# Expert blocks of 32 rows instead of 64, with both expert products in four column groups of the array

### What is the reference?

```python
def _hier_moe(h, w_group, b_group, w_expert, b_expert, w1, w3, w2):
    ...
    pg = softmax(xt @ w_group + b_group)                 # 4 groups, top 1
    el = (xt @ w_expert + b_expert).reshape(N, 4, 8)     # 8 experts in the group, top 2
    gate = g_val[:, None] * e_val / sum(e_val)
    ...
    def expert_block(args):
        xblk, e = args
        return (silu(xblk @ w1[e]) * (xblk @ w3[e])) @ w2[e]
    ...                                                  # w1, w3: 1024 x 512, w2: 512 x 1024 per expert
    y = zeros((N, D)).at[buf_tok].add(yb * buf_w[:, None])

for l in range(2):
    x = x + mixer_l(rmsnorm(x, norm_mix[l]))
    x = x + _hier_moe(rmsnorm(x, norm_ffn[l]), ...)
out = rmsnorm(x, norm_final)
```

### What does the change do?

A block holds 32 rows instead of 64, so the router's thresholds, tables and index tiles change size (NTHR = 15 thresholds instead of 7, NBLK = 64 blocks at most instead of 48). In the first product the four pairs (w1 or w3, half of the hidden width) stand in the four column groups of the array and write one bank of PSUM; the second product writes four quarters of the output width into four groups of partitions. The hidden width is no longer worked in two halves: there is one Silu, one product, one pair of transposes and one copy a block. The row transposes of the next block now stand directly behind the first product. A block's result is copied as 128 x 256 and goes out in four stores of 32 KB instead of two of 128 KB.

```diff
-SLOT = 64
+SLOT = 32
+NTHR = T // SLOT - 1
...
-        hh2 = mw.take("hh2", [P, FH])
-        hh = hh2[0:SLOT, :]
-        sgate = mw.take("sgate", [P, FH])
-        hT = mw.take("hT", [P, FK, SLOT])
-        ysb = mw.take("ysb", [P, 512])
+        hh2 = mw.take("hh2", [P, HH])
+        hh = hh2[0:2 * SLOT, :]
+        sgate = mw.take("sgate", [P, HH])
+        hT = mw.take("hT", [P, 2, 2, SLOT])
+        ysb = mw.take("ysb", [P, 256])
...
-                    sp.wait_ge(s_g1[l], done * 2)
+                    sp.wait_ge(s_g1[l], done)
...
-                def hidden_transposes(c):
-
-                    bank = B[(2, 5)[c]]
-                    pe.transpose(bank[:, 0:P], hh2[:, 2 * c * P:2 * c * P + P], ident)
-                    return pe.transpose(bank[:, SLOT:2 * SLOT], hh[:, (2 * c + 1) * P:(2 * c + 2) * P], ident[0:SLOT, 0:SLOT])
+                def hidden_transposes():
+
+                    pe.transpose(B[2][:, 0:P], hh2[:, 0:P], ident)
+                    return pe.transpose(B[2][:, 2 * SLOT:4 * SLOT], hh[:, P:2 * P], ident[0:2 * SLOT, 0:2 * SLOT])
...
-                        for c in range(2):
-                            for k in range(KD):
-                                for j in range(2):
-                                    last = pe.matmul(B[(1, 4)[c]][j * SLOT:j * SLOT + SLOT, 0:HH], xT[:, k, :],
+                        for k in range(KD):
+                            for j in range(2):
+                                for c in range(2):
+                                    q = 2 * j + c
+                                    last = pe.matmul(B[1][q * SLOT:q * SLOT + SLOT, 0:HH], xT[:, k, :],
                                                      W13[s][:, j, k, c * HH:c * HH + HH], start=k == 0, stop=k == KD - 1)
-                            last.then_inc(s_g1[l], 1)
-                        for c in range(2):
-                            pe.wait_ge(s_h[l], 2 * b + c + 1)
-                            hidden_transposes(c).then_inc(s_htr[l], 1)
-                            if c == 0:
-                                pe.wait_ge(s_xg[l], 16 * b + 32)
-                                row_transposes().then_inc(s_xtr[l], 1)
-                                pe.wait_ge(s_w2[l][s], 16 * use)
-                                pe.wait_ge(s_yev[l], b + 1)
-                            pe.wait_ge(s_hT[l], 2 * b + c + 1)
-                            for k in range(2 * c, 2 * c + 2):
-                                for j in range(2):
-                                    last = pe.matmul(B[3][j * SLOT:j * SLOT + SLOT, :], hT[:, k, :], W2[s][:, k, j * 512:j * 512 + 512],
-                                                     start=k == 0, stop=k == FK - 1)
+                        last.then_inc(s_g1[l], 1)
+                        pe.wait_ge(s_xg[l], 16 * b + 32)
+                        row_transposes().then_inc(s_xtr[l], 1)
+                        pe.wait_ge(s_h[l], b + 1)
+                        hidden_transposes().then_inc(s_htr[l], 1)
+                        pe.wait_ge(s_w2[l][s], 16 * use)
+                        pe.wait_ge(s_yev[l], b + 1)
+                        pe.wait_ge(s_hT[l], b + 1)
+                        for k in range(FK):
+                            for m in range(4):
+                                last = pe.matmul(B[3][m * SLOT:m * SLOT + SLOT, 0:256], hT[:, k % 2, k // 2, :], W2[s][:, k, m * 256:m * 256 + 256],
+                                                 start=k == 0, stop=k == FK - 1)
                         last.then_inc(s_g2[l], 1)
...
-                    for c in range(2):
-                        act.wait_ge(s_g1[l], 2 * b + c + 1)
-                        act.activation(sgate[SLOT:P, c * HH:c * HH + HH], B[(1, 4)[c]][0:SLOT, 0:HH], ACT.Silu).then_inc(s_sg[l], 1)
-                    for c in range(2):
-                        act.wait_ge(s_htr[l], 2 * b + c + 1)
-                        act.activation(hT[:, 2 * c:2 * c + 2, :].rearrange("p k s -> p (k s)"), B[(2, 5)[c]][:, 0:2 * SLOT], ACT.Copy
-                                       ).then_inc(s_hT[l], 1)
+                    act.wait_ge(s_g1[l], b + 1)
+                    act.activation(sgate[2 * SLOT:P, :], B[1][0:2 * SLOT, 0:HH], ACT.Silu).then_inc(s_sg[l], 1)
+                    act.wait_ge(s_htr[l], b + 1)
+                    act.activation(hT[:, :, :, :].rearrange("p a c s -> p (a c s)"), B[2][:, 0:4 * SLOT], ACT.Copy).then_inc(s_hT[l], 1)
                     act.wait_ge(s_g2[l], b + 1)
-                    act.wait_ge(s_yst[l], 32 * b + 1)
-                    act.activation(ysb[:, :], B[3][:, :], ACT.Copy).then_inc(s_yev[l], 1)
+                    act.wait_ge(s_yst[l], 64 * b + 1)
+                    act.activation(ysb[:, :], B[3][:, 0:256], ACT.Copy).then_inc(s_yev[l], 1)
                     act.wait_ge(s_yev[l], b + 2)
-                    for j in range(2):
-                        act.dma_start(y[bass.ds(b, 1), :, j * 512:j * 512 + 512].rearrange("b s n -> (b s) n"),
-                                      ysb[j * SLOT:j * SLOT + SLOT, :]).then_inc(s_yst[l], 16)
+                    for m in range(4):
+                        act.dma_start(y[bass.ds(b, 1), :, m * 256:m * 256 + 256].rearrange("b s n -> (b s) n"),
+                                      ysb[m * SLOT:m * SLOT + SLOT, :]).then_inc(s_yst[l], 16)
...
-                    dve.tensor_tensor(xT[:, :, :], B[0][:, :].rearrange("p (k s) -> p k s", k=KD), gain, ALU.mult).then_inc(s_xT[l], 1)
+                    dve.tensor_tensor(xT[:, :, :], B[0][:, 0:KD * SLOT].rearrange("p (k s) -> p k s", k=KD), gain, ALU.mult).then_inc(s_xT[l], 1)
 
                 dve.wait_ge(s_xtr[l], 1)
                 rows()
                 with dve.Fori(0, tot) as b:
-                    for c in range(2):
-                        dve.wait_ge(s_sg[l], 2 * b + c + 1)
-                        dve.tensor_tensor(hh[:, c * HH:c * HH + HH].rearrange("q (a p) -> q a p", a=2),
-                                          B[(1, 4)[c]][SLOT:P, 0:HH].rearrange("q (p a) -> q a p", a=2),
-                                          sgate[SLOT:P, c * HH:c * HH + HH].rearrange("q (p a) -> q a p", a=2), ALU.mult
-                                          ).then_inc(s_h[l], 1)
+                    dve.wait_ge(s_sg[l], b + 1)
+                    dve.tensor_tensor(hh[:, :].rearrange("q (a p) -> q a p", a=2), B[1][2 * SLOT:P, 0:HH].rearrange("q (p a) -> q a p", a=2),
+                                      sgate[2 * SLOT:P, :].rearrange("q (p a) -> q a p", a=2), ALU.mult).then_inc(s_h[l], 1)
                     dve.wait_ge(s_xtr[l], b + 2)
                     rows()
...
-                pool.wait_ge(s_yst[l], 32 * tot + 1)
+                pool.wait_ge(s_yst[l], 64 * tot + 1)
```

More of the change, by code:

```diff
@@ L36 @@
 for _n, _w in (("ident", P), ("blk64", P), ("mean128", P), ("tri", P), ("ones", P), ("triexp", NE + 1),
-               ("thr", 7), ("iota", SLOT), ("dia32", 32), ("tok", TT), ("eps6", 1), ("eps5", 1),
+               ("thr", NTHR), ("iota", NBLK + 1), ("dia32", 32), ("tok", TT), ("eps6", 1), ("eps5", 1),
                ("ropec", TT * HD), ("ropes", TT * HD)):
@@ L215, in build @@
         blkI = keep2.take("blkI", [1, NE + 1], I32)
-        nbk = keep2.take("nbk", [NE, 16])
+        nbk = keep2.take("nbk", [NE, NTHR + 3])
         nbb = keep2.take("nbb", [NE, P], BF16)
-        thrm = keep2.take("thrm", [P, 8, 7])
+        thrm = keep2.take("thrm", [P, 8, NTHR])
         BB = ctx.enter_context(nc.psum_tensor("bank", [P, 8, 512], F32))
@@ L1254, in router @@
                 link(dve.tensor_copy(nbk[:, 0:1], B[3][0:NE, 0:1]))
[L1255 to L1258, removed]
+                link(dve.tensor_tensor(nbk[:, 1:1 + NTHR], nbk[:, 0:1].broadcast_to([NE, NTHR]), cst("thr")[0:NE, :], ALU.is_gt))
+                link(dve.tensor_reduce(nbk[:, NTHR + 1:NTHR + 2], nbk[:, 1:1 + NTHR], AX, ALU.add))
+                link(dve.tensor_scalar(nbk[:, NTHR + 2:NTHR + 3], nbk[:, NTHR + 1:NTHR + 2], 1.0, None, ALU.add))
+                dve.tensor_copy(nbb[:, :], nbk[:, NTHR + 2:NTHR + 3].broadcast_to([NE, P])).then_inc(s_nb, 1)
                 dve.wait_ge(s_cnt, 2 * l + 2)
@@ L1262, in router @@
                 dve.wait_ge(s_bst, 2 * l + 2)
-                link(dve.tensor_tensor(thrm[:, :, :], bcast(rk[:, 0, :], 7), cst("thr").unsqueeze(1).broadcast_to([P, 8, 7]), ALU.is_ge))
+                link(dve.tensor_tensor(thrm[:, :, :], bcast(rk[:, 0, :], NTHR), cst("thr").unsqueeze(1).broadcast_to([P, 8, NTHR]), ALU.is_ge))
                 link(dve.tensor_reduce(rk[:, 1, :], thrm[:, :, :], AX, ALU.add))
@@ L1274, in router @@
                 link(dve.tensor_copy(sloti[:, :], rk[:, 5, :]))
-                dve.tensor_tensor(slotsel[:, :, :], it.unsqueeze(1).broadcast_to([P, 8, SLOT]), bcast(rk[:, 4, :], SLOT), ALU.is_equal)
+                dve.tensor_tensor(slotsel[:, :, :], it[:, 0:SLOT].unsqueeze(1).broadcast_to([P, 8, SLOT]), bcast(rk[:, 4, :], SLOT), ALU.is_equal)
```

(10 more changed lines are left out.)

### What does the profiler show before the change?

The page is one execution under the profiler, slowest core; times in us unless marked ns, Lnnn a source line. Parts: engine busy times, 40 slices in busy tenths (PEclk is TensorE's granted clock), DMA queues, the critical chain, the costliest instruction groups (busy, mean ns, idle before and its releaser), DMA issues.

```text
span 1803.8 us, 25964 instructions
## 1 busy us (share of the span) xinstructions
PE 1484.5 (82%) x9806; PEld 878.5 (49%) x9807; DVE 466.0 (26%) x985; ACT 528.0 (29%) x1001; POOL 138.8 (8%) x212
## 2 busy tenths in 40 slices
PE   4998984998788788783999887867988999789992
PEld 3865672554344344341788443634544555345551
DVE  4344634111011011012422876341101111011113
ACT  3425731222112112112322577421212222112222
POOL 2020000000000000002000000000000000000002
PEclk9999996999999899896999999988999999999996
DMA  3362035999999999995223100466999999999994
GB/s 136 106 235 118 2 150 230 344 401 406 399 409 406 394 413 404 395 412 198 90 95 104 41 23 11 187 279 236 390 399 404 348 392 400 399 410 387 389 377 162
DMA packets 75873, 499.70 MB, mean 277 GB/s; under 512 B 7560, under 2 KB 8584, under 8 KB 43056
## 3 DMA queue, kind: packets, MB, share of 16 engines
q1 hardware_dynamic: 52848, 438.72, 61.6%
q0 software_dynamic: 11200, 39.85, 6.6%
q10 hardware_dynamic: 11776, 20.46, 3.0%
HBM read 465.93 MB, written 33.06 MB: 277 GB/s over the span
## 4 chain that ended last, share of the span: by engine, by line
PE 55%; DMA 28%; DVE 6%; issue 5%; ACT 5%; POOL 1%; SPq 0%; POOLq 0%; DVEq 0%; ACTq 0%
DMA w<-in_w 25%; PE bank L707 19%; PE bank L365 16%; PE bank L721 7%; PE bank L522 2%; PE bank L624 1%; DVE HN L994 1%; PE bank L687 1%; DMA xg<-hn_dram,icol 1%; PE bank L604 1%; PE bank L693 1%; PE bank L651 1%; PE bank L493 1%; POOL YG L1390 1%; PE bank L582 1%
## 5 line engine op out<-in xcount | busy, mean ns | idle before, releaser
L707 PE MATMUL bank<-w,xT 128*64 128x256 f32 x4480 | 532.4, 398 | 104.4 <-DMA w<-in_w 95.3
L707 PEld LDWEIGHTS bank<-w,xT 128*64 128x64 f32 x4480 | 338.8, 144 | 325.5 <-issue 189.1
L1304 DVE TENSOR_TENSOR hh<-bank,sgate 64x256 f32<-64x256 f32 x140 | 59.6, 426 | 901.7 <-ACT sgate L950 901.7
L721 PE MATMUL bank<-w,hT 128*64 128x512 f32 x1120 | 271.2, 605 | 25.7 <-ACT hT L953 25.7
L950 ACT ACTIVATE sgate<-bank 64x256 f32<-64x256 f32 x140 | 52.7, 376 | 388.5 <-PE bank L707 386.7
L721 PEld LDWEIGHTS bank<-w,hT 128*64 128x64 f32 x1120 | 68.1, 136 | 119.9 <-issue 79.8
L950 ACT ACT_TABLE_LOAD x70 | 89.8, 1283 | 110.1 <-issue 110.1
L336 DVE TENSOR_TENSOR wlo<-raw,whi 128x512 fp32r<-128x512 f32 (+1 forms) x112 | 74.8, 680 | 166.3 <-ACT whi L328 166.2
L328 ACT ACTIVATE whi<-raw 128x512 fp32r<-128x512 f32 (+1 forms) x112 | 67.4, 616 | 170.2 <-PE bank L365 169.7
L953 ACT ACTIVATE hT<-bank 128x128 f32<-128x128 f32 x140 | 38.9, 278 | 207.9 <-PE bank L694 202.4
L365 PE MATMUL bank<-whi,hi 128*128 128x512 f32 x224 | 89.5, 400 | 3.6 <-DVE wlo L336 3.6
(11 more groups left out here) (214 smaller groups left out, 1439.7 us busy)
## 6 DMA issues: line engine op xcount, KB each, us to landing
w<-in_w SPq DMA_DIRECT2D x192, 2048.0 KB, 35.3
y_dram<-ysb ACTq DMA_DIRECT2D x140, 128.0 KB, 8.5
raw<-in_od_w_in SPq DMA_DIRECT2D x12, 1024.0 KB, 5.1
y_dram<-zeros POOLq DMA_DIRECT2D x2, 4096.0 KB, 19.6
raw<-in_ev_w_in SPq DMA_DIRECT2D x6, 1024.0 KB, 5.0
raw<-in_ev_w_out SPq DMA_DIRECT2D x4, 1024.0 KB, 5.0
hn_dram<-HN POOLq DMA_DIRECT2D x2, 2048.0 KB, 18.4
raw<-in_od_w_out SPq DMA_DIRECT2D x4, 1024.0 KB, 4.8
```

The costliest lines, as they stand in the source:

```text
L707: last = pe.matmul(B[(1, 4)[c]][j * SLOT:j * SLOT + SLOT, 0:HH], xT[:, k, :], W13[s][:, j, k, c * HH:c * HH + HH], start=k == 0, stop=k == ...
L721: last = pe.matmul(B[3][j * SLOT:j * SLOT + SLOT, :], hT[:, k, :], W2[s][:, k, j * 512:j * 512 + 512], start=k == 0, stop=k == FK - 1)
L1304: dve.tensor_tensor(hh[:, c * HH:c * HH + HH].rearrange("q (a p) -> q a p", a=2), B[(1, 4)[c]][SLOT:P, 0:HH].rearrange("q (p a) -> q a p", ...
```

### How long did it take before?

| | |
|---|---|
| median of 3 runs | 1812.38 us |
| profiled execution | 1805.64 us, span 1803.8 us |
| TensorE matmul busy | 1484.5 us (82%), mean granted clock 0.929 |
| ScalarE, VectorE, GpSimd busy | 528.0 us (29%), 466.0 us (26%), 138.8 us (8%) |
| DMA | 499.70 MB, mean 277 GB/s |
| chain that ended last | PE 55%, DMA 28%, DVE 6%, issue 5%, ACT 5% |
| expert stages | about 303 to 810 us and 1226 to 1757 us of the span |
| stores of block results (L960) | 140, two for each of 70 blocks |

### What did the forecast say?

The weight stream was taken to stay the bound: 22 us less gather and store traffic and a few fewer layer 1 stalls, partly eaten by experts with two or more blocks, gave 1790 us, range 1752 to 1862.

### Did it help?

The kernel now needs 0.71% more time.

The changed kernel took 1823.06 us (median of 9 runs, 1817.87 to 1826.49) beside 1808.46 us of the kernel before in the same session: a ratio of 1.0071, 95% interval 1.0053 to 1.0089. It is slower, by some 15 us. The profiled execution has a span of 1823.3 us against 1803.8.

A forecast was written before the change was run, and what follows sets the result against it.

The forecast's parts named there:

- The weight stream bounds the stages: Both layers' expert stages: DMA engines full at 402 GB/s, an expert's 6.3 MB taking 15.6 us, stay the bound after the change.
- 96 blocks, 1.5 for every expert: Block loop: experts receive 32 rows on average, so an estimated 1.5 blocks for each of 64 experts, 96 instead of 70.
- Smaller traffic, -22 us: Gathers and stores on the DMA queues: fewer bytes save 18 + 15 us of full DMA time, less a third: -22 us.
- the third taken off for the smaller packets: Gather and store saving of 18 + 15 us: reduced by a third for 1 KB packets, leaving -22 us.
- TensorE's block shrinks: TensorE's products in a block: first 3.6 to 4.5 us instead of 7.13, second 1.9 us instead of 2 x 1.94.
- 9 to 9.5 us a block, so that 1.5 blocks stay below the 15.6 us of an expert's weights: Block loop: 9 to 9.5 us a block, 14 us for 1.5 blocks, just below the weights' 15.6 us.
- the ring of one result tile: End of each block: ScalarE issues four stores, and the result's tile is free only when they land, 8.5 us after issue.
- The way to slower: Block loop: four serial stores, landing and eviction set 11 us a block, 1056 us for 96, ending near 1850; slower given 0.30.
- The rival: Block loop, posed for the follow-up runs: more blocks, undivided path, gather and lower clock cost the time; no chance given.

### Why was the prediction wrong?

The forecast was 1790 us, 0.55 for faster, with 1752 to 1862 as range; the kernel took 1823.06 us, ratio 1.0071 (1.0053 to 1.0089), so the range held it and the direction was wrong. **The main cause is the landing of the blocks' result stores**: the 32-row block is short enough that the single result tile is not free again when the next block is ready. In the changed kernel the eviction waited 286.3 us for stores (53 times); in the kernel before once, for 2.4 us. With a second result tile, and ScalarE's table load out of the loop, no such wait was left and the kernel took 1794.24 us, 0.9907 of the kernel before. With the table load out alone it took 1812.54 us (1.0006). So, with the load taken out first, the table load is worth 0.65% and the landing, in the same ring, 0.99%, some 12 and 18 us; the other order was not run. Without the two the kernel lies near the 1790 us that were forecast. A second cost was not removed by any run: the four heaviest experts of layer 1 have 19 blocks for 10, and took 195.6 us for 134.9, and still 179.6 with the second tile.

Point by point:

- *The weight stream bounds the stages.* In layer 0 this held for the time and only nearly for the mechanism: the DMA engines stayed full and the stage took 517.5 us against 521.1, although it had 45 blocks instead of 32. But TensorE waited for weights only 3 times (21.4 us; before 21 times, 68.7 us), landings made up 56% of the chain there, and the second tile with the table load out still took 13.5 us off. Wrong in layer 1, where the DMA share fell to 0.50, 0.71 and 0.83 in three windows, and the stage rose from 542.6 to 567.0 us. That is the loss.
- *96 blocks, 1.5 for every expert.* The count was right, 95. To treat them as evenly spread was not: in layer 1 four experts have 4, 5, 6 and 4 blocks. While one of them works, the two other slots of the ring of weights fill, and then the stream stops. For such an expert the block's period counts in full, and where the blocks double it must fall to half of 13.1 us to break even. In the changed kernel the heavy experts' later blocks took 7.9 to 9.8 us where they did not wait for stores, and with the second tile and the load out of the loop 7.3 us at best, still above 6.6.
- *Smaller traffic, -22 us.* Gathers and stores moved 12.05 MB less, as computed (11.8). Their two queues' share of the DMA engines fell from 9.6% of 1803.8 us to 7.7% of 1823.3, by some 33 us; the third taken off for the smaller packets did not show. With two tiles and the table load out, where TensorE waits for weights again, layer 0's stage took 504.0 us, 17.1 less than before.
- *TensorE's block shrinks.* Right for the first product, which takes 4.2 us a block by its busy time (3.6 to 4.5 forecast), 7.6 before. The second was forecast at 1.9 us, and takes 1.93 at full clock but 3.64 in many blocks, 2.8 on average (268.7 / 95): a term set too low.
- *9 to 9.5 us a block, so that 1.5 blocks stay below the 15.6 us of an expert's weights.* **This is the step that failed.** The prediction named the ring of one result tile (eviction, issues, landing), put the landing at 8.5 us and then left it out of the sum. Layer 0's evictions follow each other at 11.4 us on average ((822.4 - 322.8) / 44), and the chain there is landings of 7.4 to 11.3 us plus 0.4 of eviction and 1.4 to 1.9 of issues. An eviction of 0.4 us, three issues of 0.56 (two took 1.13 us in the kernel before) and the last store's landing of 8.5 already give 10.6 us; the 9.5 could not be had with one tile. At 11.4 us, 1.4 blocks take 16.0 us, just over the 15.6 us of an expert's weights.
- *The way to slower.* It was told as this mechanism, the ring of stores setting 11 us a block, but priced at 1850 us and given 0.30. The mechanism came, at 11.4 us a block in layer 0; the price was too high, as this pace is close to the weights' own (16.0 us for 15.6).

The rival, that the number of blocks and their undivided path cost the time whatever the stores do, falls as the cause of the sign: with 95 blocks, the same path and two tiles the kernel is faster than before. It keeps a real part in layer 1. Of the 60.7 us that the four heavy experts lost, 44.7 are left with the second tile and the table load out, and layer 1's stage still took 546.4 us, 3.8 more than before. Between heavy experts the block there waits for the gather of its rows (7 to 8 us in the chain). No run took out what the lower clock costs there.

### What carries over to other kernels?

When a block of a loop gets shorter, write down for every single-buffered tile the ring eviction, issues, landing, next eviction, and compare it with the new block time: a landing that was hidden at 13.1 us a block was not at 9. A second tile of 1 KB a partition turned a loss of 0.7% into a gain of 0.9%, once the table load too had left the ring. And where work is cut by counts from the data, price the heaviest items by themselves: twice the blocks pay only if a block takes under half the time, and here 7.3 us at best stood against 13.1.

### What did the runs show of the hardware that was not expected?

- Fewer, larger stores can be much slower: one of 128 KB whose slowest dimension is 4 left 60 packets a block fewer in the queue, which fits 4 completions instead of 16 for each of four stores, and the kernel took 2054.8 us instead of 1823.06 with the same bytes and the same 1 KB rows.
- ScalarE's table load of 1283 ns came back in every turn of a loop that needs one table only, since the function ahead of the loop was of another table. A Silu ahead of it left 2 loads in place of 95, which was worth 0.65% in the changed kernel and nothing in the kernel before.
- The granted clock was lower in the runs in which TensorE was busy for a smaller share of the span: 0.929 at 82% before, 0.857 at 74% in the changed kernel, 0.808 at 66% with the slow single store, and 0.875 at 74% with two tiles, where the share is the same but the clock a little higher. The same second product took 3.64 us at a granted clock of 0.50 (1511.4 to 1515.0 us), after TensorE had waited 2.52 us, and 1.93 us at 1.00 (1521.1 to 1523.0 us) a block later, after a wait of 0.27 us: the two levels of 1.2 and 2.4 GHz. What part of the loss is the clock's own was not measured by a run.
